# The last units of each stage in another order, and one wait moved to the product that needs it

**Profiler page.** The page is one execution under the profiler, slowest core; times in us unless marked ns, Lnnn a source line. Parts: engine busy times, 40 slices in busy tenths (PEclk is TensorE's granted clock), DMA queues, the critical chain, the costliest instruction groups (busy, mean ns, idle before and its releaser), DMA issues.

```text
span 5281.1 us, 86169 instructions; the slowest of 8 cores (5094.6 to 5281.1 us)
## 1 busy us (share of the span) xinstructions
PE 4885.1 (93%) x31988; PEld 3121.5 (59%) x31988; DVE 2229.2 (42%) x3789; ACT 939.9 (18%) x1850; POOL 574.7 (11%) x750
## 2 busy tenths in 40 slices
PE   0599999999898999999999999999899599999998
PEld 0365666665455666666666666666576366666665
DVE  7334343445345435445562455544434421221235
ACT  1300000001530510000032100000533540000002
POOL 0100000001200300000021000000643130000000
PEclk9887888888899999999999999999999799999999
DMA  9575656655647476776656666763546735334343
GB/s 275 136 162 134 146 142 147 142 138 133 121 81 187 85 180 171 175 175 170 166 131 145 175 171 169 174 143 71 128 93 126 149 77 91 73 73 76 70 72 89
DMA packets 317945, 708.36 MB, mean 134 GB/s; under 512 B 86752, under 2 KB 128224, under 8 KB 279904
## 3 DMA queue, kind: packets, MB, share of 16 engines
q0 software_dynamic: 51232, 335.66, 36.1%
q1 hardware_dynamic: 266304, 367.18, 22.4%
HBM read 1006.66 MB, written 31.72 MB: 197 GB/s over the span
## 4 chain that ended last, share of the span: by engine, by line
PE 81%; DMA 7%; DVE 4%; issue 2%; ACT 2%; SPq 2%; POOL 1%; another core or an unknown queue 0%; DVEq 0%; ACTq 0%; POOLq 0%
PE bank L1162 51%; PE bank L1176 24%; DMA SB<-adaw 5%; PE bank L1214 2%; DVE SB L1430 2%; PE bank L1272 2%; PE bank L1246 1%; PE bank L1186 1%; POOL SB L1640 1%; DMA yphase<-SB 1%; SPq L1752 1%; DMA SB<-wstream 1%; ACT SB L1302 1%; SPq L1733 0%; DVE SB L1459 0%
## 5 line engine op out<-in xcount | busy, mean ns | idle before, releaser
L1162 PE MATMUL bank<-SB 128*128 128x352 bf16 x19200 | 3036.4, 323 | 33.6 <-DVE SB L1479 12.7
L1162 PEld LDWEIGHTS bank<-SB 128*128 128x128 bf16 x19200 | 1926.0, 101 | 1109.9 <-issue 35.7
L1176 PE MATMUL bank<-SB 128*128 128x352 bf16 x9216 | 1489.6, 323 | 49.0 <-DVE SB L1479 22.8
L1176 PEld LDWEIGHTS bank<-SB 128*128 128x128 bf16 x9216 | 922.3, 101 | 574.0 <-issue 59.8
L1430 DVE SCALAR_TENSOR_TENSOR SB<-SB 128x512 f32<-128x512 f32 x1080 | 815.8, 755 | 422.3 <-DMA SB<-adaw 388.2
L1495 DVE SCALAR_TENSOR_TENSOR SB<-bank,SB 128x352 f32<-128x352 f32 x1248 | 722.6, 583 | 482.3 <-PE bank L1176 475.3
L1479 DVE TENSOR_TENSOR SB<-SB,bank 128x352 bf16<-128x352 f32 x528 | 274.3, 520 | 1426.2 <-PE bank L1162 1396.2
L1316 ACT ACTIVATE SB<-bank 128x352 f32<-128x352 f32 x528 | 244.7, 464 | 2606.9 <-PE bank L1162 2605.8
L1632 POOL DMA_DIRECT2D SB<-wstream x324 | 174.2, 538 | 3852.2 <-PE bank L1162 2513.6
L1640 POOL TENSOR_TENSOR SB<-SB 128x352 f32<-128x352 f32 x264 | 251.3, 966 | 556.2 <-DVE SB L1459 450.6
L1289 ACT ACTIVATE SB<-SB 128x352 bf16<-128x352 f32 x336 | 162.3, 494 | 278.8 <-DVE SB L1495 201.3
(11 more groups left out here) (80 smaller groups left out, 1062.8 us busy)
## 6 DMA issues: line engine op xcount, KB each, us to landing
SB<-wstream POOLq DMA_DIRECT2D x295, 1024.0 KB, 9.4
SB<-adaw SPq DMA_DIRECT2D x1152, 256.0 KB, 4.4
SB<-wstream POOLq DMA_DIRECT2D x32, 768.0 KB, 7.5
xspill<-SB SPq DMA_DIRECT2D x20, 704.0 KB, 4.1
SB<-xspill SPq DMA_DIRECT2D x20, 704.0 KB, 7.1
SB<-xT SPq DMA_DIRECT2D x3, 2816.0 KB, 18.4
outT<-SB SPq DMA_DIRECT2D x12, 704.0 KB, 3.4
SB<-hphase SPq DMA_DIRECT2D x48, 88.0 KB, 3.3
```

What stands on the lines that cost most here:

```text
L1162: ins = e.matmul(bank[z[0]][:, 0:TN], lhsT=pc[:, kc * 256 + half * 128:kc * 256 + half * 128 + 128], rhs=hb[:, kc, ts_[ti]], start=(kc == ...
L1176: ins = e.matmul(bank[y[0]][:, 0:TN], lhsT=pc[:, j * 512 + dcl * 128:j * 512 + dcl * 128 + 128], rhs=AB[:, chunks[j], ts_[ti]], start=(j = ...
```

**Old kernel.**

- Time, median of 3 runs: 5118.81 us (5118.39 to 5126.71)
- Span of the profiled execution, slowest core: 5281.1 us
- Spans of cores 0 to 3 in it: 5094.6, 5098.4, 5104.5, 5107.7 us
- Granted TensorE clock, cores 0 to 3: 0.982, 0.979, 0.978, 0.967
- Granted TensorE clock, cores 4 to 7: 0.943, 0.944, 0.930, 0.940
- PE busy: 4885.1 us, 93%
- VectorE busy: 2229.2 us, 42%
- ScalarE busy: 939.9 us, 18%
- GpSimd busy: 574.7 us, 11%

**Computes.**

```python
cond = jax.nn.silu(c)
for i in range(DEPTH):                       # 2
    mod = (cond @ ada_w[i] + ada_b[i]).reshape(bsz, 3, 3, D_MODEL)
    shift, scale, gate = mod[:, :, 0], mod[:, :, 1], mod[:, :, 2]
    h = modulate(rms_norm(x, norm_g[i, 0]), shift[:, 0], scale[:, 0])
    x = x + 0.5 * gate[:, 0, None, :] * swiglu_ffn(h, ffn_w_in[i, 0], ffn_w_out[i, 0])
    h = modulate(rms_norm(x, norm_g[i, 1]), shift[:, 1], scale[:, 1])
    y = gmlp_mixer(h, ...) if i == 0 else conv_mixer(h, ...)
    x = x + gate[:, 1, None, :] * y
    h = modulate(rms_norm(x, norm_g[i, 2]), shift[:, 2], scale[:, 2])
    x = x + 0.5 * gate[:, 2, None, :] * swiglu_ffn(h, ffn_w_in[i, 1], ffn_w_out[i, 1])
return rms_norm(x, final_g)                  # x: (2, 4096, 2048); SwiGLU hidden: 5632
```

**Patch.** In `out_tilewise` the input units of tiles 0 and 1 come first, then the outputs of tile 0, the input units of tile 2, and the outputs of tiles 1 and 2. The norm of tile 0 is started inside tile 2's input units; the norm of tile 1 after the first output of tile 2. The wait for the newest `AB` block stood ahead of the first product of an output unit; now product 0 waits for all chunks but the last two, product n-2 for the last but one, and product n-1 for the last.

```diff
     def out_unit(self, idx, i, n, dc, ti, chunks):
         bank = self.ynext()
-        last = max(self.ab_at[c, ti] for c in chunks)
-        self.emit("out", bank, i, n, dc, ti, chunks, self.piece_wait(i), last[1] if self.once("ab", last) else None)
+        made = {}
+        ats = [self.ab_at[c, ti] for c in chunks]
+        for j, at in ((0, max(ats[:-2])), (n - 2, max(ats[:-1])), (n - 1, max(ats))):
+            if self.once("ab", at):
+                made[j] = at[1]
+        self.emit("out", bank, i, n, dc, ti, chunks, self.piece_wait(i), made)
...
         got = [self.acquire(spec_of(dq)) for dq in range(4)]
         self.ada_ready(idx + 1)
+        pre(0, None)
+        pre(1, None)
         for ti in range(NT):
             self.ada_hold = ti == NT - 1
-            pre(ti, (lambda: self.next_norm(ti - 1, start_norm)) if ti > 0 else None)
+            if ti == 1:
+                pre(2, lambda: self.next_norm(0, start_norm))
             for dc in range(KC):
                 tok = self.out_unit(idx, got[dc // 4], n, dc, ti, chunks)
+                if ti == 2 and dc == 0:
+                    self.next_norm(1, start_norm)
                 self.stat(dc, ti)
...
-                    if made:
-                        e.wait_ge(*sem(made))
                     for j in range(n):
+                        if j in made:
+                            e.wait_ge(*sem(made[j]))
```

**Effect.** The kernel needs nearly the same time, 0.3% less.

With the change the kernel takes 0.997 of the time of before (95% interval 0.9957 to 0.9982), some 15 us less: 5104.63 us is the median of 11 runs, 5092.61 us the lowest, against 5109.90 us for the lowest of before.

The account below looks back on a forecast made before the run. TensorE was taken to bound the kernel at the stage ends. Of 32.6 us of removed waits, 5, 3 and 7 us come back, leaving 17.6, say 17 us less: 5102 us, with a range of 5088 to 5120.

Parts of the forecast that it names:

- Removed waits: At a tile's first output, TensorE's waits for the newest AB block, 32.6 us over the whole span; nearly all should go.
- the finer waits add little: Inside an output unit: with blocks made long before, waiting chunk by chunk adds little to the 32.6 us; no size given.
- VectorE's backlog: Where VectorE was behind with the matrix sums, its backlog can return as waits for a free bank: 5 us back.
- The last sum of squares of tile 1: Now behind one output unit instead of a longer input unit: about 0.7 us in five stages, 3 us back.
- The norm squeezed ahead of the convolution: Tile 1's norm loses 9.6 us of tile 2's input units; its 27 us GpSimd part brings 7 us of new waiting.
- The strongest other side: Squeezed norm also holds up ScalarE in five stages, 8 us each: about 5131 us; slower by over 0.2% had chance 0.08.

**Why the prediction held, and where its terms were off.**

**The main cause.** The kernel became 0.3% faster (0.997 of before, 0.9957 to 0.9982; 5102 us was forecast, 5104.63 measured), because the outputs of a tile no longer follow its last input unit. Before, TensorE waited 33.0 us in five stage ends (from the first product of the last input units to the last output product) for the newest activation block; after, not once. With the new order alone, and the old wait ahead of the first product, the kernel took 0.9964 of before (0.9941 to 0.9986) and no output product waited for a block, so the order by itself pays in full, and nothing shows of the finer wait under it. About half was given back: 17.4 us of other waits appeared in the same stage ends, 14.0 us of them at the sum of squares.

**Removed waits: 32.6 us were forecast, 33.0 measured.** This step was read well, and so was that the finer waits add little to the new order. It holds only beside the order: by themselves they cut these waits to 17.3 us, since seven products run ahead of each, and shortened the stage ends from 538.6 to 525.1 us, as much as the whole change (524.2). Whether the kernel's time falls with them stays open (0.9995 of before, 0.9959 to 1.0032).

**VectorE's backlog: 5 us were forecast, as waits for a free bank.** It was mis-sized and came mostly in another form. With the matrix sums held back one tile earlier, the waits in the ends of the first three stages fell from 8.3, 3.7 and 2.7 us to 3.8, 1.2 and 0.3: 9.4 us were VectorE standing at or busy with a matrix sum ahead of the updates of x. Only the second stage's were waits for a bank (2.4 us) as forecast, with 1.0 us more for a finished matrix sum; those of the first and third came through the square to the sum of squares. The Trainium skill ("Perfetto Trace Analysis", Tensor Engine Instruction) says that ScalarE, VectorE and GpSimd are strict first in, first out; the trace agrees, since an update of x (at 1163.37 us) starts only behind the matrix sum (1162.70 us) that waited 3.01 us for its data.

**The last sum of squares of tile 1: 0.7 us in five stages, 3 us, were forecast.** The size came out, the reason did not. In the first four stages the wait at this place is 0.27 us, in the last it is 2.40 us, 3.5 us in all; that the sum is near 3 us is luck. What costs in the last stage is the start of tile 1's norm after tile 2's first output: 1.28 us of table load and 0.56 us of root on ScalarE, then 2.35 us of reciprocal on VectorE, ahead of the next update. That stage end gained nothing (96.5 us before, 96.4 after), though its 3.6 us of waits for blocks were gone; on four cores the granted clock also fell behind this wait, and they took 97.2 us against 95.5 on the others. With the finer waits alone in the old order, where this norm still starts inside an input unit, it took 93.5 us. The Trainium skill ("ScalarE: Activation LUTs", What ACT_TABLE_LOAD costs) puts the load at about 1283 ns, and the trace agrees with 1.28 us.

**The norm squeezed ahead of the convolution: 7 us were forecast, 3.9 measured** (1.9 us for an affine step, 2.0 us at sums of squares). GpSimd's part was counted as 27 us, but that is a misreading: a pair of multiplications and a bias were left off its end, and it took 31.1 us before the change and 30.0 after. In the same place the waits of the convolution's input products for a gating step on VectorE fell from 6.2 to 4.1 us, which the forecast did not have, so the net cost was 1.8 us.

**The strongest other side, a squeezed norm that costs 8 us a stage, did not come.** With the norm of tiles 0 and 1 cut to 16 columns the stage ends of the changed kernel fell by 17.6 us (524.2 to 506.6), 12.3 of them ahead of the convolution; but the kernel before fell by 26.2 (538.6 to 512.4) with the same cut. The norm is heavier in the old order: there its steps on ScalarE stand ahead of an activation that TensorE waits for at once, and made 13 of the 33 us. So the order gains by hiding the norm, which was not in the forecast, and with the norm cut it is worth only 5.8 us in the stage ends, and nothing that the time shows (0.9939 of before in the old order, 0.9934 in the new).

That the sum held within 3 us is in part luck, as misses worked against each other. In the stage ends more came back than was counted (17.4 us against 8). Against that, less came back beside the convolution (3.9 against 7, and 2.1 of it made good there), and the time after the last product fell by 1.3 us, which the forecast did not have.

**What to carry to other kernels.**

When an order removes a wait, look for what else hangs on the engine that was late: here a late activation on ScalarE came back three output units on, through VectorE's next update, at a product of another kind. Instructions put into an in-order queue "in the gaps" (a matrix sum, a root and its reciprocal) belong where the next thing behind them is not waited for; moving their start from an input unit to an output unit cost the last stage its whole gain. And test the small half of a change alone: under the large half it may be idle, while by itself it shortened the same stretches as much. Last, a page shows the slowest core: the larger share of matrix data in it, with the sums held back, stood on two cores of eight.

**What the runs showed of the hardware.**

A gap on TensorE can cost more than itself. Stretches of core 3 after the change (us, then busy us and instructions per engine, granted clock, DMA share, GB/s): one with the gap of 4.55 us and what follows it, and one with the gap of 2.40 us and what follows.

```profile
1144.00:1148.60 4.60, 0.10 (x1) 0.00 (x0) 2.73 (x5) 3.77 (x7) 4.55 (x5) 0.74 0.96 175
1148.60:1152.50 3.90, 3.85 (x14) 2.10 (x15) 1.22 (x3) 2.91 (x6) 3.81 (x6) 0.50 0.93 285
```

```profile
5052.00:5055.90 3.90, 1.50 (x9) 0.83 (x9) 3.80 (x5) 0.50 (x1) 0.00 (x0) 1.00 0.01 2
5055.90:5060.00 4.10, 4.06 (x28) 2.72 (x29) 3.83 (x9) 1.86 (x4) 0.00 (x0) 1.00 0.35 127
```

In and after the longer gap the granted clock is 0.74 and then 0.50 (1.2 of 2.4 GHz), and eight output products took 2.55 us instead of 1.36; after the shorter gap it stays at 1.00. But core 3 alone would mislead. The same gap of 2.40 us on core 0, and what follows it:

```profile
5045.40:5047.80 2.40, 0.03 (x1) 0.06 (x1) 2.30 (x5) 0.50 (x1) 0.00 (x0) 1.00 0.01 3
5047.80:5051.80 4.00, 4.00 (x17) 2.15 (x18) 2.72 (x6) 1.49 (x3) 0.00 (x0) 0.58 0.35 127
```

Over the 4 us behind that gap the mean of the granted clock was 0.58 to 0.63 on cores 0, 1, 2 and 5, and 1.00 on cores 3, 4, 6 and 7: the first four took 97.2 us for this stage end, the others 95.5 us. Behind the gap of 4.55 us in the first stage it was 0.50 to 0.63 on all eight cores, and behind the gaps of 1.3 to 1.95 us in the same five stage ends it was 1.00 on every core. The Trainium skill ("TensorE: Matmul & The Clock Gate", What's actually happening) says that the clock is set by how busy the array has been of late; the stretches shown agree with it. So one wait of 4.55 us cost more than the same time in waits under 2 us, and the one of 2.40 us in the last stage did so on half of the cores.
